# Counting keys above a threshold: one accumulating compare, or a packed 16-bit compare and a sum over pairs

## The edit

The 16-bit digit of every key is packed into `digit`: the upper half by a copy ("pack"), the lower half, clamped, by a second instruction of "build". A pass on VectorE becomes two instructions. `compare` writes 0x4300 or 0x4301 per key as int16; `add_up` reads pairs of them as f32 and adds the halves of the row with an accumulator, so that one number holds two counts (even keys in units of 1, odd keys in units of 2**-16 of it). GpSimd takes the two apart and compares with ScalarE's count. A read of logits stands between the two instructions where there is one. The model's price of a VectorE count and the split follow. The mask is made from an int8 code (ScalarE) and the running number of equal keys, in place, and scaled by 2**100 at the end; the sign of the mask, the row maximum and the exponent's scale are turned round.

```diff
-    step = float(1 << (15 - i % 16))
-    ch.link(e.tensor_scalar(dlt[:, x], cD[:, x], TOPK - 0.25 if alone(t) else kk[:, x], step, ALU.is_ge, ALU.mult))
-    moved = e.tensor_scalar(thr[:, x], dlt[:, x], thr[:, x], -max(step / 2, 1.0), ALU.add, ALU.add)
+    e.wait_ge(sem("thr", t), event(t, i + 1 if i < 16 else i + 2))
+    ch.link(e.tensor_scalar(thrm[:, x], thr[:, x], -max(step / 2, 1.0), None, ALU.add))
+    e.wait_ge(sem("cnt", t), counted(t, i + 1 if i < 16 else i + 2))
+    ch.link(e.tensor_scalar(kk[:, x], cA[:, x], 0.5 / 65536, (2 * TOPK - 0.5 - n_act) / 131072, ALU.mult, ALU.add))
+    e.wait_ge(sem("found", t), found(t, i) + 1)
+    ch.link(e.tensor_scalar(whole[:, x], cD[:, x], 256.0, ROUND, ALU.min, ALU.add))
+    ch.link(e.tensor_scalar(whole[:, x], whole[:, x], -ROUND, -65535.0 / 65536, ALU.add, ALU.mult))
+    ch.link(e.tensor_scalar(dlt[:, x], cD[:, x], whole[:, x], kk[:, x], ALU.add, ALU.is_ge))
+    moved = e.tensor_scalar(thr[:, x], dlt[:, x], step, thrm[:, x], ALU.mult, ALU.add)
...
-    e.tensor_scalar(junk[:, used(t, 0, N)], src[:, 0:N], value, None, ALU.is_ge, ALU.add, accum_out=cD[:, x:x + 1]).then_inc(sem("found", t), 1)
+def compare(t, i):
+    N, x = splits[t, i], slice(side(t), side(t) + 1)
+    e.wait_ge(sem("thr", t), event(t, i + 1 if i < 16 else i + 2))
+    ch.ready()
+    ch.then(e.tensor_scalar(hit[:, used(t, 0, N)], digit[:, used(t, 0, N)], thr[:, x], float(HIT), ALU.is_ge, ALU.add))
+
+def add_up(t, i):
+    N, x = splits[t, i], slice(side(t), side(t) + 1)
+    pairs = hit[:, used(t, 0, N)].bitcast(F32)
+    ch.ready()
+    wait(e, sem("found", t), found(t, i))
+    e.scalar_tensor_tensor(pairs[:, 0:N // 4], pairs[:, 0:N // 4], -2.0 * HITS, pairs[:, N // 4:N // 2], ALU.add, ALU.add, accum_out=cD[:, x]).then_inc(sem("found", t), 1)
...
+    ch.link(e.memset(thr[:, x], -0.5))
+    e.tensor_copy(digits, high).then_inc(sem("thr", t), 1)
...
-    e.scalar_tensor_tensor(keys, mark[:, used(t, 0, N)], 131072.0, low, ALU.min, ALU.add).then_inc(sem("thr", t), 1)
+    ch.link(e.scalar_tensor_tensor(keys, hit[:, used(t, 0, N)].bitcast(BF16), 131072.0, low, ALU.min, ALU.add))
+    e.tensor_scalar(digits, keys, 65536.0, -OFFSET, ALU.max, ALU.add).then_inc(sem("thr", t), 1)
...
-    ch.then(e.scalar_tensor_tensor(mark[:, part], runs[:, part], need[:, me], mark[:, part], ALU.is_lt, ALU.mult))
+    ch.then(e.scalar_tensor_tensor(kept[:, part], kept[:, part], need[:, me], code[:, part], ALU.is_ge, ALU.is_lt))
...
-    e.tensor_tensor(kept[:, every], mark[:, every], kept[:, every], ALU.subtract).then_inc(s["kept"], 1)
+    e.tensor_scalar(kept[:, every], kept[:, every], BIG, None, ALU.mult).then_inc(s["kept"], 1)
...
+rate = lambda i: VECTOR if i == 32 else 0.51 * VECTOR
...
-    share = (ahead / len(shared) + VECTOR * N) / (VECTOR + SCALAR) / N
-    n_act = 32 * round(N / 32 * min(max(share, 0.125), 0.875))
-    splits[t, i] = N - n_act
+    share = (ahead / len(passes) + rate(i) * N) / (rate(i) + SCALAR) / N
+    n_act = 64 * round(N / 64 * min(max(share, 0.0625), 0.875))
+    splits[t, i] = N - max(n_act, 64)
```

More of the change, by code:

```diff
@@ L662, in phase_attend @@
         r = sb("at_relu", [P, 3, 2, CUT])
-        key = sb("at_key", [P, 2, SEQ]); junk = sb("at_junk", [P, SEQ], mybir.dt.int8); mark = sb("at_mark", [P, SEQ], BF16); runs = sb("at_runs", [P, SEQ], BF16); drop = sb("at_drop", [P, 2, SEQ], BF16)
+        key = sb("at_key", [P, 2, SEQ]); digit = sb("at_digit", [P, SEQ], mybir.dt.int16); hit = sb("at_hit", [P, SEQ], mybir.dt.int16); code = sb("at_code", [P, SEQ], mybir.dt.int8); drop = sb("at_drop", [P, 2, SEQ], BF16)
         flips = sb("at_flips", [P, CUT], I32); causal = sb("at_causal", [P, P]); early = sb("at_early", [P, 3 * P], BF16)
@@ L676, in phase_attend @@
         FILL = 0.7
+        HIT, ROUND = 0x4300, 1.5 * 2.0 ** 23
+        HITS = 128.0 + HIT / 65536.0
+        OFFSET = 98304.0
         STEPS = [[0], [1], *([30 - x, x] for x in (14, 13, 12, 11)), [31], [30], [29], [28], *([30 - x, x] for x in (3, 4, 5, 6, 7, 8, 9, 10)), [15], [2]]
@@ L687, in phase_attend @@
         width = lambda t, c: min(CUT, L(t) - c * CUT)
-        alone = lambda t: len(STEPS[STEP[t]]) > 2
         half = lambda t: STEP[t] % 2
@@ L701, in phase_attend @@
         event = lambda t, i: 35 * len(before(t)) + i
-        counted = lambda t, i: sum(1 if alone(x) else 34 for x in before(t)) + ((i >= 17) if alone(t) else i)
+        counted = lambda t, i: 34 * len(before(t)) + i
         found = lambda t, i: 33 * len(before(t)) + i
@@ L705, in phase_attend @@
         used = lambda t, a, b: slice(first(t) + a, first(t) + b)
-        PIECES = [("pass", i) for i in range(16)] + [("spread", 0), ("build", 0)] + [("pass", i) for i in range(16, 33)]
+        PIECES = [("pack", 0)] + [("pass", i) for i in range(16)] + [("spread", 0), ("build", 0)] + [("pass", i) for i in range(16, 33)]
         VECTOR, SCALAR = 1.042e-3, 0.834e-3
-        LOAD = {"spread": (0, 1), "build": (1, 0), "equal": (0.5, 0), "under": (0, 1), "scan": (2, 0), "excess": (1, 0), "join": (0.5, 0)}
+        LOAD = {"pack": (0.5, 0), "spread": (0, 1), "build": (1.5, 0), "equal": (0.5, 0), "under": (0, 1), "scan": (2, 0), "excess": (1, 0), "scale": (0.25, 0)}
+        rate = lambda i: VECTOR if i == 32 else 0.51 * VECTOR
         parts = lambda t, n: [(a, min(a + n, L(t))) for a in range(0, L(t), n)]
@@ L745, in phase_attend @@
                     due(base + 4, "mask", (t, what, 0))
-            pieces = [(t, *x) for t in group_of(k - 2) for x in [("scan", x) for x in parts(t, 1024)] + [("excess", x) for x in parts(t, 2048)] + [("join", 0)]]
+            pieces = [(t, *x) for t in group_of(k - 2) for x in [("scan", x) for x in parts(t, 1024)] + [("excess", x) for x in parts(t, 2048)] + [("scale", 0)]]
             for n, x in enumerate(pieces):
@@ L778, in phase_attend @@
             passes = [(t, i) for t, n, i in beat.get("find", []) if n == "pass"]
-            v += 0.2 * len(passes)
-            a += sum(0 if alone(t) else 0.4 for t, i in passes)
-            v += sum(VECTOR * L(t) for t, i in passes if alone(t))
+            v += sum(0.2 if i == 32 else 0.35 for t, i in passes)
+            a += 0.4 * len(passes)
             for t, n, x in beat.get("mask", []) + [x for x in beat.get("find", []) if x[1] != "pass"]:
@@ L787, in phase_attend @@
             pe += sum(ARRAY * width(t, c) for t, p, c in beat.get("turn", []) + beat.get("pv", [])) + sum(0.7 * ARRAY * width(t, c) for t, c, hh in beat.get("wsum", []))
-            shared = [(t, i) for t, i in passes if not alone(t)]
-            counts = sum(L(t) for t, i in shared) * VECTOR * SCALAR / (VECTOR + SCALAR)
-            fills.append(int(max(0.0, FILL * max((v + a) / 2 + counts, 1.6 * len(shared)) - pe) / ARRAY))
+            counts = sum(L(t) * rate(i) * SCALAR / (rate(i) + SCALAR) for t, i in passes)
+            fills.append(int(max(0.0, FILL * max((v + a) / 2 + counts, 1.6 * len(passes)) - pe) / ARRAY))
             ahead += v - a
@@ L793, in phase_attend @@
                 N = L(t)
-                if alone(t):
-                    splits[t, i] = N
-                    continue
-                share = (ahead / len(shared) + VECTOR * N) / (VECTOR + SCALAR) / N
-                n_act = 32 * round(N / 32 * min(max(share, 0.125), 0.875))
-                splits[t, i] = N - n_act
-            ahead = max(min(ahead + sum(VECTOR * splits[x] - SCALAR * (L(x[0]) - splits[x]) for x in shared), 4.0), -4.0)
+                share = (ahead / len(passes) + rate(i) * N) / (rate(i) + SCALAR) / N
+                n_act = 64 * round(N / 64 * min(max(share, 0.0625), 0.875))
+                splits[t, i] = N - max(n_act, 64)
+            ahead = max(min(ahead + sum(rate(i) * splits[t, i] - SCALAR * (L(t) - splits[t, i]) for t, i in passes), 4.0), -4.0)
         with nc.Block() as block:
@@ L855, in decide @@
                     x = slice(side(t), side(t) + 1)
+                    earlier = before(t)[-1:]
+                    step = float(1 << (15 - i % 16))
                     ch.ready()
[L857 to L862, removed]
@@ L863, in decide @@
-                    e.wait_ge(sem("found", t), found(t, i) + 1)
-                    earlier = before(t)[-1:]
                     if i == 32:
+                        e.wait_ge(sem("cnt", t), counted(t, i + 2))
+                        ch.link(e.tensor_scalar(kk[:, x], cA[:, x], -0.5, n_act / 2 - TOPK - 0.5 + SHIFT, ALU.mult, ALU.add))
+                        e.wait_ge(sem("found", t), found(t, i) + 1)
                         for x_ in earlier:
                             e.wait_ge(s["kept"], x_ - 1)
-                        e.tensor_scalar(need[:, x], cD[:, x], BIG, (SHIFT - TOPK - 0.5) * BIG if alone(t) else kk[:, x], ALU.mult, ALU.add).then_inc(sem("needed", t), 1)
+                        e.tensor_scalar(need[:, x], cD[:, x], kk[:, x], None, ALU.add).then_inc(sem("needed", t), 1)
@@ L882, in decide @@
                             e.wait_ge(s["under"], x_ - 1)
```

(81 more changed lines are left out.)

9 lines of the change are left out of this document (4 added, 5 removed).

## The program it belongs to

```python
scores = indexer_scores(iqb, iwb, ik)                       # 128 queries x 4096 keys, f32
scores = jnp.where((key_pos[None, :] <= qpos[:, None])[None], scores, -jnp.inf)
_, idx = lax.top_k(scores, n_sel)                           # n_sel = 256; ties: the lower index first
valid = idx <= qpos[None, :, None]
return selected_attention(qb, gather_rows(k, idx), gather_rows(v, idx), valid)
```

## Baseline

| | |
|---|---|
| time, median of 3 (lowest, highest) | 6961.29 us (6954.81, 6975.01) |
| span of the profiled execution | 6965.6 us |
| TensorE busy | 6170.4 us (89%) |
| VectorE busy | 4272.6 us (61%) |
| ScalarE busy | 4092.7 us (59%) |
| GpSimd busy | 1750.0 us (25%) |

### Profiler output for the unedited kernel

The page is one execution under the profiler, slowest core; times in us unless marked ns, Lnnn a source line. Parts: engine busy times, 40 slices in busy tenths (PEclk is TensorE's granted clock), DMA queues, the critical chain, the costliest instruction groups (busy, mean ns, idle before and its releaser), DMA issues. The chain is left out here.

```text
span 6965.6 us, 109293 instructions
## 1 busy us (share of the span) xinstructions
PE 6170.4 (89%) x36862; PEld 3839.1 (55%) x36862; DVE 4272.6 (61%) x9687; ACT 4092.7 (59%) x6364; POOL 1750.0 (25%) x4379
## 2 busy tenths in 40 slices
PE   6999999799999999999999989798999699999960
PEld 2888888234444444444444455574555467767740
DVE  1555555698988888989999986544666510011027
ACT  0555555799998899999999987322333122222125
POOL 0111111253311223333333322001111133333335
PEclk8999999999999999999999999979999799999985
DMA  6111111000000000000000000333333388888888
GB/s 220 43 43 48 45 47 33 10 8 6 8 8 6 6 6 6 7 7 9 9 9 8 8 7 7 129 122 94 100 105 100 135 327 333 328 324 336 326 307 311
DMA packets 282078, 695.46 MB, mean 100 GB/s; under 512 B 105301, under 2 KB 151381, under 8 KB 241652
## 3 DMA queue, kind: packets, MB, share of 16 engines
q0 software_dynamic: 68256, 424.70, 16.5%
q1 hardware_dynamic: 210176, 251.94, 11.1%
q10 hardware_dynamic: 3190, 13.05, 0.5%
HBM read 552.03 MB, written 137.70 MB: 99 GB/s over the span
## 5 line engine op out<-in xcount | busy, mean ns | idle before, releaser
L1110 DVE TENSOR_SCALAR_CACHE_REDUCE at_junk<-at_key,at_thr 128x1376 int8<-128x1376 f32 (+50 forms) x990 | 1484.0, 1507 | 56.4 <-POOL at_thr L872 29.4
L906 ACT ACTIVATE at_junk<-at_key,at_thr 128x1056 int8<-128x1056 f32 (+48 forms) x990 | 1106.6, 1120 | 70.6 <-POOL at_thr L872 51.7
L1169 DVE CUSTOM_DVE_ANT_0 at_sm<-at_pS,at_drop 128x512 f32<-128x512 f32 (+3 forms) x1136 | 715.2, 646 | 119.8 <-PE at_pS L996 117.9
L996 PE MATMUL at_pS<-keep_KT,at_q 64*128 64x512 f32 (+3 forms) x2304 | 616.0, 611 | 85.2 <-DVE at_mx L1169 81.6
L1027 PEld LDWEIGHTS at_pT<-keep_ident,at_sm 128*128 128x128 f32 x4224 | 463.0, 142 | 397.4 <-issue 363.9
L955 ACT ACTIVATE at_pt_sb<-at_pT 128x1024 f32<-128x1024 f32 (+2 forms) x576 | 547.2, 950 | 161.0 <-PE at_pT L1027 158.4
L1027 PE MATMUL at_pT<-keep_ident,at_sm 128*128 128x128 f32 x4224 | 592.3, 282 | 6.7 <-ACT at_sm L948 3.6
L1038 PE MATMUL at_pO<-at_pt_sb,keep_V 128*64 128x128 f32 x8448 | 594.8, 282 | 0.7 <-DVE at_oT L1182 0.7
L862 POOL TENSOR_SCALAR at_kk<-at_cnt_act 128x1 f32<-128x1 f32 x960 | 231.3, 241 | 1412.8 <-ACT at_junk L906 1314.1
L2197 DVE TENSOR_TENSOR ex_gu<-ex_pg,ex_sg 128x256 f32<-128x256 f32 x96 | 40.8, 425 | 878.8 <-ACT ex_sg L2179 878.8
L1007 PE MATMUL at_pD<-keep_IKT,at_iq 32*128 32x512 f32 (+3 forms) x2060 | 558.9, 619 | 8.8 <-ACT at_relu L930 8.1
(11 more groups left out here) (447 smaller groups left out, 10468.1 us busy)
## 6 DMA issues: line engine op xcount, KB each, us to landing
scratch_ys<-ex_y SPq DMA_DIRECT2D x96, 512.0 KB, 2.6
scratch_x<-mx_x SPq DMA_DIRECT2D x33, 512.0 KB, 6.5
scratch_h<-mx_h SPq DMA_DIRECT2D x33, 512.0 KB, 2.6
cb_x<-scratch_x SPq DMA_DIRECT2D x33, 512.0 KB, 5.5
pj_x<-in_x_prompt SPq DMA_DIRECT2D x32, 512.0 KB, 3.4
mx_x<-in_x_prompt SPq DMA_DIRECT2D x32, 512.0 KB, 5.8
out_y_prompt<-cb_out SPq DMA_DIRECT2D x32, 512.0 KB, 4.6
scratch_qT<-pj_qT SPq DMA_DIRECT2D x33, 384.0 KB, 2.5
```

Source lines behind the costliest of these rows:

```text
L906: e.activation(junk[:, used(t, at.start, at.stop)], src[:, at], ACT.Sign, bias=bias, scale=-1.0, accum_out=cA[:, x:x + 1]).then_inc(sem("c ...
L996: last = e.matmul(pS[:, kv, 0:w], Q[rows, t % 4, p, :], KT[rows, c * CUT:c * CUT + w], start=True, stop=True)
L1110: e.tensor_scalar(junk[:, used(t, 0, N)], src[:, 0:N], value, None, ALU.is_ge, ALU.add, accum_out=cD[:, x:x + 1]).then_inc(sem("found", t), 1)
L1169: e.tensor_tensor_reduce(sm[:, kv, at:at + w], pS[:, kv, 0:w], gone, -HD ** -0.5, -NEG, ALU.add, ALU.min, mx[:, pair(t, p) % 2, kv, c:c + ...
```

## Measured

Change in run time: +6.6%.

The kernel after takes 7430.05 us (median of 4, 7420.43 to 7433.52) against 6968.15 us: a ratio of 1.0657 with a 95% interval from 1.0634 to 1.0681. It is 462 us slower.

The account below looks back on a forecast made before the run. VectorE and ScalarE, both nearly full, were taken to set the pace from about 1300 to 4200 us. The terms: 6961 - 165 - 65 + 80 (ramp) + 60 = 6871 us; predicted 6870 us, between 6730 and 7030 us.

Parts of the forecast that it names:

- +60 to +100: Ramp without attention: GpSimd becomes the bound, about 132 passes lose 0.5 to 0.8 us each, 60 to 100 us.
- -165 and +60: Paired stretch: some 660 passes gain about 0.25 us each, 165 us; 60 us given back for slower GpSimd operations.
- most of -65: Single, mostly long tiles: 200 passes gain about 65 us more from less VectorE and ScalarE work.
- In the paired stretch 2.05 us fits under 2.42 us: Paired stretch: six GpSimd operations with the wake-up, 2.05 us, fit within a shortened pass of 2.42 us.
- gave back 60 us for the rest: Paired stretch: 60 us allowed because GpSimd's operations already average 0.30 us there, against 0.26 us alone.
- What the count costs: VectorE's count per pass: compare and sum by estimate 0.9 us for both, against 1576 ns for the accumulating compare.
- 0.25 us per pass and engine: VectorE and ScalarE: about 0.25 us less each per pass, after column shifting, the pack and second build instruction.
- What that is worth: Search passes: the work saved on VectorE and ScalarE shortens the kernel by 165 us (paired) and 65 us (single).
- The other side: Search: VectorE's new instructions hold up GpSimd, decision 2.9 us, paired stretch GpSimd-bound, about 7080 us; slower had chance 0.30.

## Review

### Why the prediction was wrong

The forecast was 6870 us, a gain of 91, with a range up to 7030; the kernel took 7430, a loss of 462.

**The main cause.** The new VectorE instructions hold up GpSimd's small operations (one that begins under them does not end before they do), and the change doubled the number of these on the chain from one threshold to the next. With VectorE's two instructions exchanged for two of the same length that do not hold GpSimd up, everything else as after, the kernel took 7097.5 us: 333 of the 462 us are hold-up. The other 130 us are the longer chain less what the shorter count gains: six operations in place of three cost 170 us with the old count and 201 us with the exchanged instructions, and these with three operations gain 71 us. Neither half does it alone: the new count with a three-operation decision (the decoding of the packed count left out) took 6945 us.

The mechanism is in the timeline: a one-column operation of GpSimd that begins under the fast compare or the two-input sum ends only 0.05 to 0.25 us after that instruction does (0.63 us under a sum where it takes 0.22 alone). The six took 2.22 us on average, where their shortest ones add up to 1.45. The Trainium skill, in "SBUF — State Buffer", section "Who interferes with whom", says that GpSimd shares a pair of SBUF ports with VectorE: an instruction of VectorE that uses both ports for speed shuts out a GpSimd instruction that starts after it until it ends, one with two SBUF inputs contends with a GpSimd instruction that reads SBUF, and the form of the compare that also writes an accumulator is not among those that take both ports. The trace agrees: with the accumulating forms the six fell to 1.70 us, and with the two-input sum alone replaced by an accumulating one of one input and twice the elements, to 2.02 us (the kernel then took 7355 us).

**Where the time went, against the terms of the forecast.** The table gives three stages of the search in us, each from its first threshold update by GpSimd to the first of the next stage (in the trace of before these stand at 1303.81, 1548.54, 1939.29, 2644.66 and 4114.30 us, in that of after at 1309.55, 1698.28, 2121.57, 2855.41 and 4555.22; the paired steps are the second and the fourth stretch together). The two columns between before and after have the exchanged instructions that do not hold GpSimd up.

| stage | before | no hold-up, three operations | no hold-up, six operations | after | change that was forecast |
|---|---|---|---|---|---|
| ramp: two paired steps without attention beside them | 245 | 235 | 315 | 389 | +60 to +100 |
| ten paired steps (two tiles in turn) beside attention | 1860 | 1792 | 1886 | 2123 | -165 and +60 |
| four steps with one long tile | 705 | 707 | 731 | 734 | most of -65 |

These stages hold 435 of the 462 us.

**"In the paired stretch 2.05 us fits under 2.42 us": this is the step that failed.** The forecast took the six operations undisturbed, found their sum shorter than a pass, and gave back 60 us for the rest. The paired steps lost 263 us where 105 were to be won. Without hold-up, six operations cost 94 us there over three, though they are shorter than a pass and GpSimd was busy only 236 of 400 us (from 3300 us on): they lie on the chain, and each of the two counting engines waited some 320 us for the threshold between 1100 and 4700 us. Hold-up added the other 237 us. With 2.2 us of operations and some 0.5 us of gaps between them, a decision then takes 2.7 us of GpSimd before any wait for a count; the pass went from 2.67 to 3.13 us in the same 400 us, and VectorE and ScalarE waited 583 and 582 us for the threshold.

**What the count costs: right in direction, the estimate low.** The forecast said 0.9 us for compare and sum in place of 1.58; they took 1.25 us between 1600 and 4200 us, partly because columns moved over from ScalarE (a count of VectorE covers 1656 columns on average in place of 1313). Over the whole kernel VectorE lost 281 us of work and ScalarE 192, close to the 0.25 us per pass and engine that was forecast. This step did not fail.

**What that is worth: far too high, the second step that failed.** The forecast took 230 us for it, as if the pass would shorten by what VectorE and ScalarE save. Without hold-up and with three operations the kernel gained 71 us: 68 in the paired steps in place of 165, and nothing in those with one long tile. The forecast said that VectorE and ScalarE set the pace, at 368 and 372 of 400 us busy; TensorE, at 378 in the same 400 us of before, was fuller than both and stands nowhere in it. In the kernel without hold-up and with three operations TensorE is busy 382 of 400 us in the stretch where VectorE has fallen to 331, and VectorE's idle time before a read of logits, ended by TensorE, is 266 us from 1100 to 4800 us where it was 118 before. That points to TensorE as the bound; no run took work off it, so this stays argued.

**The ramp: right for the longer decision, without the hold-up.** In the first two searched steps, with no attention beside them, GpSimd was forecast to become the bound, at a loss of 60 to 100 us. It did: the pass went from 1.58 us (eight passes from 1500 us on) to 2.62 us (six from 1403 us on). With six operations and no hold-up the two steps lost 70 us, as forecast; with hold-up they lost 144.

**The other side was named, but priced too low.** The strongest way to a slower kernel was said to be just this hold-up, with a decision of 2.9 us, a paired stretch bound by GpSimd, and 7080 us in all. The hold-up was right, and the decision of 2.7 us near it. The price was set against a gain of which a third was there (71 of 230 us), and left the ramp at its undisturbed loss. And GpSimd was not quite the bound: in the whole search it still waited 293 us for ScalarE's counts and 238 us for VectorE's.

**TensorE's clock.** Its granted clock (1.00 is the higher of its two levels, 2.4 GHz) averaged 1.00 between 3300 and 3700 us before and 0.91 after, where it was busy 349 of 400 us in place of 378. When hold-up was taken away and nothing was done for TensorE, it was back at 0.96. With more matmuls without a use (the fill) it was at 1.00 and the kernel at 7777 us: TensorE, busy 389 of 400 us, was then a bound itself. What share of the loss a milder fill could win back was not tried.

### What to carry to other kernels

Before you make an instruction of one engine faster, look at which other engine sits in the same loop and whether the faster form disturbs it: here a compare that costs less on VectorE made every small operation on GpSimd dearer, and the loop goes through both. Operations that decode a packed result are best kept off the chain from one decision to the next (how, no run here tried); three more links of one column each cost 170 us in 960 rounds even beside the old count. And before you count a saving on two engines that are 92 and 93% busy as time, look at the third: here TensorE was at 94%, and the saving of 0.25 us a pass brought less than a third of its sum.

### What the runs showed of the hardware that was not expected

- An instruction of VectorE that does twice the elements can be the cheaper one for the kernel: the one-input sum took 0.95 us in place of 0.56, and the kernel fell from 7430 to 7355 us.
- The compare from int16 to int16 runs at about 0.26 ns an element (0.25 us for 128 columns, 0.92 us for 2688, in the timeline of after), four times as fast as the accumulating form that reads the same type in the kernel before (1.05 ns an element, from 1476 ns for 1216 columns and 1744 ns for 1472). The Trainium skill, in "VectorE: DVE Perf Modes", section "The perf-mode tier table", gives the four-fold rate for bf16; the trace shows it for int16 with a threshold per partition too.
- The time of an undisturbed GpSimd operation on a single column goes by its operands: 0.19 to 0.22 us with constants, 0.26 to 0.30 with one pointer, 0.38 for the one that adds one pointer and compares with another (shortest ones of the timelines). Some 0.09 us lie between two that are linked.
- It is not the length of VectorE's instruction that holds GpSimd up but its form: 0.61 and 0.55 us of accumulating instructions left the six operations at 1.70 us, and 0.63 and 0.56 us of the fast compare and the two-input sum made them 2.22.
